# Late weight slots over the tensors given up first, q normalised as its own step, key and value transposes in two steps

**Profile.** One profiled execution on the slowest core, in us unless ns is written; L12 is line 12 of the kernel. 1 busy time (PEld: TensorE's weight loads), 2 busy tenths in 40 slices (PEclk: granted clock), 3 DMA queues, 4 the chain that ended last, 5 costly groups with the idle time before them and its releaser, 6 DMA issues.

```text
span 431.1 us, 10835 instructions; the slowest of 8 cores (426.2 to 431.1 us)
## 1 busy us (share of the span) xinstructions
PE 389.8 (90%) x4586; PEld 288.2 (67%) x4586; DVE 214.2 (50%) x537; ACT 178.6 (41%) x370; POOL 131.0 (30%) x152
## 2 busy tenths in 40 slices
PE   2999999989886988997789999998899999999994
PEld 2777786768664676645578778675666767676773
DVE  0387889865865354733385712212211456655201
ACT  4655577888722554264824435052202211111021
POOL 1255497873421111107446994100000000000000
PEclk9999999999996899998999999999979999999998
DMA  7996514041001102289613674799999999999901
GB/s 196 292 322 214 197 49 146 2 146 49 2 3 54 53 10 77 83 261 309 240 49 114 181 243 129 220 326 305 333 340 336 306 333 324 337 305 336 327 31 36
DMA packets 23995, 82.08 MB, mean 190 GB/s; under 512 B 3270, under 2 KB 4326, under 8 KB 23820
## 3 DMA queue, kind: packets, MB, share of 16 engines
q1 hardware_dynamic: 22950, 78.56, 57.1%
q0 software_dynamic: 784, 2.82, 1.8%
q10 hardware_dynamic: 214, 0.03, 0.0%
HBM read 78.50 MB, written 2.89 MB: 189 GB/s over the span
## 4 chain that ended last, share of the span: by engine, by line
PE 68%; DVE 11%; POOL 6%; ACT 6%; issue 5%; DMA 3%; ACTq 0%; SPq 0%; DVEq 0%; POOLq 0%
PE pg L811 53%; PE pm L811 10%; POOL t_WL L2185 3%; DMA t_more_raw<-in_weights_dram 2%; PE pg L920 1%; POOL t_lev L2196 1%; DMA t_kvT<-in_x_dram 1%; ACT t_tmp L1782 1%; DVE t_XL L1274 1%; ACT L1782 1%; PE pm L1097 1%; DVE pg L1322 1%; ACT t_WH L1782 1%; DVE t_past L1261 1%; DVE t_past L1263 1%
## 5 line engine op out<-in xcount | busy, mean ns | idle before, releaser
L2185 POOL TENSOR_TENSOR t_WL<-t_raw,t_WH 128x512 fp32r<-128x512 f32 (+1 forms) x30 | 54.4, 1828 | 39.3 <-ACT t_WH L1782 39.0
L811 PE MATMUL pg<-t_XH,t_WH 128*128 128x512 f32 (+1 forms) x120 | 50.1, 418 | 2.3 <-POOL t_WL L2185 1.3
L811 PE MATMUL pg<-t_WH,t_XH 128*128 128x512 f32 x128 | 44.6, 411 | 3.6 <-DVE t_Kn L1291 2.2
L811 PE MATMUL pg<-t_XL,t_WH 128*128 128x512 f32 (+1 forms) x120 | 47.2, 394 | 0.0
L811 PE MATMUL pg<-t_XH,t_WL 128*128 128x512 f32 x112 | 43.9, 392 | 0.0
L2346 POOL TENSOR_TENSOR t_yrow<-t_x_pk,t_w_final 128x384 f32<-128x384 f32 x1 | 1.0, 997 | 136.4 <-ACT t_yrow L1782 136.4
L811 PE MATMUL pg<-t_more_raw,t_xw 128*32 128x128 f32 (+1 forms) x624 | 38.9, 311 | 0.0
L1782 ACT ACT_TABLE_LOAD x27 | 34.6, 1283 | 1.7 <-PEq L2473 1.3
L811 PEld LDWEIGHTS pg<-t_more_raw,t_xw 128*32 128x32 f32 (+1 forms) x624 | 25.1, 119 | 9.8 <-issue 3.8
L811 PEld LDWEIGHTS pg<-t_WH,t_XH 128*128 128x128 f32 x128 | 24.2, 189 | 10.6 <-issue 3.0
L811 PEld LDWEIGHTS pg<-t_XH,t_WH 128*128 128x128 f32 (+1 forms) x120 | 22.0, 183 | 10.5 <-DVE t_XL L1274 2.9
(11 more groups left out here) (330 smaller groups left out, 754.8 us busy)
## 6 DMA issues: line engine op xcount, KB each, us to landing
t_raw<-in_weights_dram SPq DMA_DIRECT2D x52, 512.0 KB, 4.9
t_more_raw<-in_weights_dram SPq DMA_DIRECT2D x43, 512.0 KB, 18.6
t_last_raw<-in_weights_dram SPq DMA_DIRECT2D x39, 512.0 KB, 19.4
t_kvT<-in_x_dram SPq DMA_DIRECT2D x4, 512.0 KB, 7.9
t_tmp<-in_mem_prompt_dram SPq DMA_DIRECT2D x1, 1024.0 KB, 11.9
t_memT<-in_mem_cols_dram SPq DMA_DIRECT2D x1, 1024.0 KB, 14.2
t_Kn<-in_cache_mem_k_dram SPq DMA_DIRECT2D x1, 1024.0 KB, 6.6
t_Vn<-in_cache_mem_v_dram SPq DMA_DIRECT2D x1, 1024.0 KB, 6.6
```

Of the source, the lines that this page charges most:

```text
L811: return pe.matmul(out, lhsT, rhs, start=start, stop=stop, skip_group_check=within)
L2185: q = pool.tensor_tensor(low_of(n)[:, m], buffer(n)[:, m], high_of(n)[:, m].bitcast(F32), ALU.subtract)
```

**Timings so far.**

| what | value |
|---|---|
| time, median of 3 runs (range) | 433.71 us (432.03 to 441.49) |
| the profiled execution's own time | 433.1 us |
| its span on the slowest core | 431.1 us (the cores: 426.2 to 431.1) |
| PE busy | 389.8 us (90%) |
| DVE, ACT, POOL busy | 214.2, 178.6, 131.0 us |
| chain that ended last, PE's share | 68% (L811, the weight products: 63%) |
| DMA, HBM read | 78.50 MB |

**Task.**

```python
def layer(x, mem_k, mem_v, ...):
    mix = mixing_block(rmsnorm(x, norm_mix), ...)      # gated DeltaNet, RG-LRU, HGRN2, then w_out
    x = x + mix
    x = x + memory_cross_attention(rmsnorm(x, norm_attn), mem_k, mem_v, w_q, w_o)
    f, conv_new = conv_ffn(rmsnorm(x, norm_ffn), conv, w_up, conv_w, conv_b, w_down)
    return x + f

def memory_kv(mem, norm_mem, w_k, w_v):
    mn = rmsnorm(mem, norm_mem)
    return mn @ w_k, mn @ w_v                          # 256 x 1024 each

# inside mixing_block, for the gated DeltaNet (4 heads of 128):
q = l2norm(q) * (DK_A ** -0.5)
k = l2norm(k)
o_a, a_s_new = gated_delta_rule(q, k, v, g, beta, a_s)  # chunks in order, a state from one to the next
```

**Modification.** The 27 buffers of late slots are laid over other tensors, and `last_raw` is gone: memT (2), cvT (1), kvT (4), LT (2), XL (4), `raw` (4), W (6), XH (4), and the ring goes in this order. The queue waits, for a buffer's first use, for the last reader of the tensor below it. The product of q with its inverse norm on VectorE is a step of its own, `l2q`, eleven items later in the list. The step R of a tile, which transposed keys and values of both head pairs, becomes R (pair 0) and Q (pair 1).

```diff
--- before.py
+++ after.py
@@ -133,19 +133,24 @@
 
 
 
-OVER_XL, OVER_W, LAST_RAW = 4, 2 * HL, 13
-MORE_RAW = OVER_XL + OVER_W
+OVER = {"XL": 4, "W": 2 * HL, "memT": 2, "cvT": 1, "kvT": 4, "LT": 2, "XH": 4}
+HOME = {}
+for _x, _many in OVER.items():
+    HOME[_x] = list(range(RAW + sum(map(len, HOME.values())), RAW + sum(map(len, HOME.values())) + _many))
+MORE_RAW = sum(OVER.values())
+OWNER = {_i: _x for _x in HOME for _i in HOME[_x]}
 FIRST_MEM = FIRST_SLOT[G_OF[("w_k", 0)]]
-assert (FIRST_LATE - FIRST_MEM) % (RAW + OVER_XL) == 0
+MEM_RING = HOME["XL"] + [(FIRST_MEM + _i) % RAW for _i in range(RAW)]
+LATE_RING = HOME["memT"] + HOME["cvT"] + HOME["kvT"] + HOME["LT"] + MEM_RING + HOME["W"] + HOME["XH"]
+assert (FIRST_LATE - FIRST_MEM) % len(MEM_RING) == 0 and len(LATE_RING) == RAW + MORE_RAW
 BUFFER, USED_BEFORE, _last_use = {}, {}, {}
 for _n in range(len(SLOTS)):
-    _m = (_n - FIRST_MEM) % (RAW + OVER_XL) if _n < FIRST_LATE else (_n - FIRST_LATE) % (RAW + MORE_RAW + LAST_RAW)
     if _n < FIRST_MEM:
         BUFFER[_n] = _n % RAW
-    elif _m < OVER_XL:
-        BUFFER[_n] = RAW + _m
+    elif _n < FIRST_LATE:
+        BUFFER[_n] = MEM_RING[(_n - FIRST_MEM) % len(MEM_RING)]
     else:
-        BUFFER[_n] = (FIRST_MEM + _m) % RAW if _m < OVER_XL + RAW else _m
+        BUFFER[_n] = LATE_RING[(_n - FIRST_LATE) % len(LATE_RING)]
     USED_BEFORE[_n] = _last_use.get(BUFFER[_n])
     _last_use[BUFFER[_n]] = _n
 
@@ -206,11 +211,12 @@
             last = f"I{half}{ph}"
     for c in range(TILES):
         own = int(c == OWN)
-        first = ("I0Y6", "K3") if c == 0 else ((("l2", 4),) if own else ())
-        task(f"R{c}", both("gdn", c, "rows"), 0.9, 1.6, first, (f"V{c - 1}",) if c else ())
-        task(f"S{c}", both("gdn", c, "ks"), 0.9 + 0.9 * own, 1.2 + 1.4 * own, (f"O{c - 1}",) if c else (), (f"R{c}",))
+        first = ("I0Y6", "K3") if c == 0 else ((("l2q",),) if own else ())
+        task(f"R{c}", [("gdn", c, 0, "rows")], 0.45, 1.6, first, (f"V{c - 1}",) if c else ())
+        task(f"Q{c}", [("gdn", c, 1, "rows")], 0.45, 1.6, (f"R{c}",))
+        task(f"S{c}", both("gdn", c, "ks"), 0.9 + 0.9 * own, 1.2 + 1.4 * own, (f"O{c - 1}",) if c else (), (f"Q{c}",))
         task(f"V{c}", both("gdn", c, "vnew"), 0.9, 1.0, (f"S{c}",) + (("I1Y6",) if c == HALF else ()))
-        task(f"O{c}", both("gdn", c, "o"), 0.9 + 1.8 * own, 1.2 + 1.2 * own, (f"V{c}",), (f"R{c + 1}",) if c < OWN else ())
+        task(f"O{c}", both("gdn", c, "o"), 0.9 + 1.8 * own, 1.2 + 1.2 * own, (f"V{c}",), (f"Q{c + 1}",) if c < OWN else ())
     last, z = ("hg_prep", 4), (("post", G_OF[("bg_cq", 0)]), "I1Y6")
     for c in range(TILES):
         for ph in hg_phases(c):
@@ -310,7 +316,7 @@
     fill += [("tap", g, 2)] + bg[6:7] + [("tap", g, 3)] + bg[7:] + turned("bg_cq")[0]
     fill += z[:2] + turned("bg_cq")[1][:1] + take[0] + z[2:3] + [("post", g)] + turned("bg_cq")[1][1:] + z[3:5] + [("l2sq", 4), ("rg_y",)] + z[5:]
     fill += turned("z")[0] + cg[:4] + turned("z")[1][:1] + cg[4:] + turned("c_g")[0] + wk[:2] + turned("c_g")[1][:1] + wk[2:4] + take[1] + take[2]
-    fill += turned("z")[1][1:] + turned("c_g")[1][1:] + wk[4:6] + [("l2", 4)] + wk[6:] + [("post", G_OF[("w_k", 0)])]
+    fill += turned("z")[1][1:] + turned("c_g")[1][1:] + wk[4:6] + [("l2", 4)] + wk[6:17] + [("l2q",)] + wk[17:] + [("post", G_OF[("w_k", 0)])]
     fill += narrow("w_k", 1) + narrow("w_v", 0) + parts("w_v", 1)
 
     fill.append(("post", G_OF[("w_v", 1)]))
@@ -417,8 +423,6 @@
         tails = sb("tails", [P, 32])
 
 
-        memT = sb("memT", [P, KC, N_MEM])
-
         XO = sb("XO", [P, KC, N])
         Kn = sb("Kn", [P, 2, D])
         Vn = sb("Vn", [P, 2, D])
@@ -437,20 +441,21 @@
         XL = sb("XL", [P, KC, L], F32R, into=mix_ctx)
         WH = sb("WH", [P, HL, KC * P], F32R, into=mix_ctx)
         WL = sb("WL", [P, HL, KC * P], F32R, into=mix_ctx)
+        memT = sb("memT", [P, KC, N_MEM], into=mix_ctx)
+        cvT = sb("cvT", [P, 2, L], into=mix_ctx)
+        kvT = sb("kvT", [P, 8, L], into=mix_ctx)
+        LT = sb("LT", [P, TILES * HEADS, P], into=mix_ctx)
         XH = sb("XH", [P, KC, L], F32R, into=mix_ctx)
         MH, ML = (XH[:, 4 * i:4 * i + 4, :].rearrange("p k n -> p (k n)").rearrange("p (k n) -> p k n", k=KC) for i in range(2))
-        kvT = sb("kvT", [P, 8, L], into=mix_ctx)
         zT = sb("zT", [P, HEADS, N], into=mix_ctx)
         xbT = sb("xbT", [P, 2, L], into=mix_ctx)
         ckT = sb("ckT", [P, 2, L], into=mix_ctx)
         cbT = sb("cbT", [P, 2, L], into=mix_ctx)
-        cvT = sb("cvT", [P, 2, L], into=mix_ctx)
         cgT = sb("cgT", [P, 2, N], into=mix_ctx)
         pre_m = sb("pre_m", [P, 2, L + PRE], into=mix_ctx)
         NT = 12
         tmp = sb("tmp", [P, NT, 512], into=mix_ctx)
         Sa = sb("Sa", [P, 2, 512], into=mix_ctx)
-        LT = sb("LT", [P, TILES * HEADS, P], into=mix_ctx)
         gv = sb("gv", [P, 7, TILES * HEADS], into=mix_ctx)
         gv8 = gv[:, 5:7, :].rearrange("p a b -> p (a b)")
         hE = sb("hE", [P, 2, P], into=mix_ctx)
@@ -486,7 +491,6 @@
         rows_f = sb("rows_f", [P, 2, PACK], into=late_ctx)
         f_tail = sb("f_tail", [P, FB, 4, HALO], into=late_ctx)
 
-        last_raw = sb("last_raw", [P, LAST_RAW, KC * P], into=late_ctx)
         rows_a = sb("rows_a", [P, 2, PACK], into=late_ctx)
         ug = sb("ug", [P, 2, 2, KEEP], into=late_ctx)
         uv = sb("uv", [P, 2, 2, KEEP], into=late_ctx)
@@ -586,7 +590,7 @@
         def buffer(n):
 
             i = BUFFER[n]
-            return raw[:, i, :] if i < RAW else more_raw[:, i - RAW, :] if i < RAW + MORE_RAW else last_raw[:, i - RAW - MORE_RAW, :]
+            return raw[:, i, :] if i < RAW else more_raw[:, i - RAW, :]
 
         def loaded(n):
 
@@ -636,7 +640,7 @@
         own_loaded = sem("own_loaded")
         keys_loaded = sem("keys_loaded")
         values_loaded = sem("values_loaded")
-        w_loaded = [sem(f"w_loaded{i}") for i in range(RAW + MORE_RAW + LAST_RAW)]
+        w_loaded = [sem(f"w_loaded{i}") for i in range(RAW + MORE_RAW)]
         stored, states_stored, mem_stored = sem("stored"), sem("states_stored"), sem("mem_stored")
         w_high = sem("w_high")
         w_low = sem("w_low")
@@ -757,6 +761,21 @@
 
         @block.sync
         def _(sp):
+            def given_up(owner):
+
+                if owner == "XL":
+                    sp.wait_ge(slot_done, LAST_SLOT[G_OF[("c_i", 1)]] + 1)
+                    sp.wait_ge(*own_pool.at(0, "own"))
+                elif owner == "memT":
+                    sp.wait_ge(*mems_pool.at(3, "lo"))
+                elif owner == "cvT":
+                    sp.wait_ge(*hg_pe.at(OWN, "v"))
+                elif owner in ("kvT", "LT"):
+                    for p in range(2):
+                        sp.wait_ge(*gdn_pe[p].at(f"V{OWN}", "ks" if owner == "kvT" else "vnew"))
+                else:
+                    sp.wait_ge(slot_done, FIRST_LATE)
+
             for n in range(len(SLOTS)):
                 for c in (2 * n, 2 * n + 1) if n < 2 else ():
                     sp.dma_start(x_nat[:, c, :], x[c * P:(c + 1) * P, :]).then_inc(x_loaded[c], 16)
@@ -781,16 +800,8 @@
                     sp.dma_start(to[:], src.rearrange("(c p) d -> p c d", p=P)).then_inc(loaded, 16)
                 if USED_BEFORE[n] is not None:
                     sp.wait_ge(*released(USED_BEFORE[n]))
-                elif RAW <= BUFFER[n] < RAW + OVER_XL:
-
-                    sp.wait_ge(slot_done, LAST_SLOT[G_OF[("c_i", 1)]] + 1)
-                    sp.wait_ge(*own_pool.at(0, "own"))
-                elif RAW <= BUFFER[n] < RAW + MORE_RAW:
-
-                    sp.wait_ge(slot_done, FIRST_LATE)
                 elif BUFFER[n] >= RAW:
-
-                    sp.wait_ge(*mo_act.at(0, "st"))
+                    given_up(OWNER[BUFFER[n]])
 
                 whole = K_OF[OUTS[SLOTS[n][0]][0]] * COLS[OUTS[SLOTS[n][0]][0]]
                 sp.dma_start(buffer(n)[:, 0:whole], weights[n, :, 0:whole]).then_inc(w_loaded[BUFFER[n]], 16)
@@ -1471,10 +1482,9 @@
                     o = kvT[:, 2 * i:2 * i + 2, :]
                     v.tensor_tensor(o, o, sums[:], ALU.mult).then_inc(*l2_dve.did(0, f"k{i}"))
 
-            def l2(n):
-                if n == 4:
-                    v.wait_ge(*l2_act.at(4, "exp"))
-                    v.tensor_tensor(l2_of(4), l2_of(4), rows_q[:], ALU.mult).then_inc(*l2_dve.did(0, "q"))
+            def l2q():
+                v.wait_ge(*l2_act.at(4, "exp"))
+                v.tensor_tensor(l2_of(4), l2_of(4), rows_q[:], ALU.mult).then_inc(*l2_dve.did(0, "q"))
 
             def exps():
 
@@ -1769,7 +1779,7 @@
                     v.tensor_copy(qT[:, 4 * h + 2 * x:4 * h + 2 * x + 2, 0:W], heads((DD, C)[x])[:, 0:2, 0:W]).then_inc(*at_dve.did(h, f"o{x}"))
 
             handlers = {"pasts": pasts, "x": x_, "split": split, "post": post,
-                        "gate_rows": gate_rows, "l2exp": l2exp, "l2": l2, "exps": exps,
```

(1 more changed line is left out.)

**Effect.** Change in run time: -1.2%.

The changed kernel takes 429.1 us in the median of 12 runs, against 434.5 us of the kernel before on the same chips. The ratio is 0.988 with a 95% interval of 0.985 to 0.991, so it is faster by 1.2%, some 5.1 us. Measured once more on another chip it came to 0.988 (0.986 to 0.990). The profiled execution has a span of 426.4 us on its slowest core.

What follows compares the result with a forecast made beforehand. The prediction took TensorE to bound the kernel where the change acts. Early loads 0 us and transposes' waits 5.4 us less 1.5 us gave some 4 us off 433.7 us: 429.8 us expected, range 425.5 to 434.

Steps and rivals of the forecast that it cites:

- That TensorE bounds the kernel and that moving 15 us of loads forward is worth 0 us by itself: Late stage: TensorE is busy for all 20.00 of each 20 us; some 15 us of transfers moved forward gain 0 us.
- That no wait for a weight slot is there: Late stage, 340 to 380 us: TensorE waits for vector and scalar results alone, with no wait for a weight slot listed.
- That the gain is the sum of the transposes' waits, 5.4 us, less 1.5 us given back: Mixer: four waits of the second head pair's transposes, 5.4 us, go; less 1.5 us, some 4 us gained.
- the step that priced its parts: Mixer: two transpose steps with weight products between fill most of the 5.4 us; q's later product removes the 2.8 us wait.
- That 1 to 2 us come back, because the last tile's chain starts later and GpSimd is nearly full: Mixer's end: about 1 to 2 us lost to the later last tile and GpSimd's weight splitting, 17.25 of 20 us busy.
- The way to the other side, a queue held up by later buffers: Later q delays last tile's buffers, the load queue and first output product: some 5 us, 437 us; no separate chance given.
- The way up, a clock kept at full speed in the first 200 us: First 200 us, granted clock 0.96 in the mean: filled waits keep full speed, 3 us more gained; no separate chance given.

**Why the prediction was right on the time and where a step failed.**

The main cause of the gain is the order of work on VectorE and TensorE between 150 and 240 us, with no change of buffers needed: the kernel before with its old buffers, q's product moved and the transposes in two steps took 431.8 us against 434.7 us (ratio 0.9925, 0.989 to 0.996), while the new places of the weight slots under the old order took 435.3 us against 434.7 us (1.001, 0.998 to 1.004). The whole change measured 0.988 (0.985 to 0.991). In the order before, VectorE stood 6.8 us in front of q's product with work for TensorE queued behind it.

**That TensorE bounds the kernel and that moving 15 us of loads forward is worth 0 us by itself: right.** The new buffers alone gave nothing, although they took the DMA engines from 0.59 to 0.99 of the time between 240 and 270 us on core 3. TensorE was busy for all 20.00 us of each 20 us from 340 to 400 us, before and after.

**That no wait for a weight slot is there: right, though it was read on one core.** On four other cores of the kernel before TensorE has one wait each in the late products, put down to "issue": 0.2, 0.4, 0.7 and, the longest, this one of core 6, in front of a product that reads a late slot:

```profile
402.88 2.38 PE L811 MATMUL pg<-t_last_raw,t_F 128*64 128x256 f32 x20 [1.49 <-issue]
```

It begins at 401.4 us, when that core's DMA engines had been busy 0.99 of the time since 380 us, so a late slot is the first suspicion. The slot had landed, though. The loads into these buffers were issued up to 374.2 us and landed at most 21.3 us later, by 395.5 us:

```profile
L796 SPq DMA_DIRECT2D t_last_raw<-in_weights_dram x13: 450/1465/3555, 353.6 to 374.2; - x13
...
DMA to landing us min/median/max: 18.5/19.5/21.3
```

What ended 1.5 us before TensorE went on is a load of instructions: 16 KB on the queue q8, from 400.0 to 401.4 us. On the other three cores the loads had landed over 1 us before the wait began. The last section has more on these waits. In two executions of the changed kernel no core has such a wait; with the loads late again under the new order two cores had 0.3 and 0.5 us, and with the order alone none had any. So these waits don't account for the 0.4% between the order alone (0.9925) and the whole change (0.988), whose intervals overlap; whether the early loads have a part in that stays open.

**That the gain is the sum of the transposes' waits, 5.4 us, less 1.5 us given back: the sum was near the measured 5.1 us, but the step that priced its parts failed.** In the changed kernel the transposes' waits went from 5.5 us to none in the mean over the cores, the waits for the evacuation of w_k's product rose from 2.0 to 3.1 us, and all waits from 150 to 275 us fell by 4.3 us. The prediction had most of the transposes' waits filled by the two steps and 2.8 us by the later q product. It so gave 2.6 us to the three waits of 0.9 us and 2.8 us to the one behind q.

With the transposes in two steps alone all of these waits went on core 3 and the kernel gained 1.3 us (0.997, 0.9945 to 0.9996, of 434.7 us), because 3.6 us of them came back as a wait for the evacuation of w_k's product, 2.2 to 5.8 us, with a lower granted clock behind it (0.92 from 200 to 240 us in the mean, 0.96 before). With q's product moved alone the transposes kept 3.4 us of waits and the kernel gained 3.0 us (0.993, 0.990 to 0.996), near the 2.8 us: the transposes' waits fell by 2.0 us and those for the evacuation by 1.3 us on core 3. Both together gained 3.3 us (0.9925, 0.989 to 0.996), so by the times it isn't shown that the two steps add anything to the moved product; by the waits they add 1.8 us (8.7 against 10.6 us in the mean). A delay of VectorE's queue was read as the wait of the one instruction that first ran into it, when others behind it shared it.

That the sum came out near the measured time may be in part luck: the granted clock from 200 to 240 us was higher in both profiles of the changed kernel (0.98 in the mean over the cores, 0.96 before, some 1 us of that stretch by an estimate), and the sum doesn't count it. With both changes of order and the old buffers it was 0.97. These are single executions, so how much of the gain is the clock isn't shown.

What VectorE stood for is plain in ScalarE's rows. This is the timeline of ScalarE on core 3 of the kernel before (start, duration):

```profile
206.09 1.28 ACT L1782 ACT_TABLE_LOAD   x1
...
208.62 1.28 ACT L1782 ACT_TABLE_LOAD   x1
209.91 0.60 ACT L1782 ACTIVATE t_rows_q<-pg 128x512 f32<-128x512 f32 x1
210.53 1.28 ACT L1782 ACT_TABLE_LOAD   x1
211.82 0.63 ACT L1782 ACTIVATE t_rows_q<-t_rows_q 128x512 f32<-128x512 f32 x1
```

and this VectorE's beside it:

```profile
205.41 0.32 DVE L1347 COPY t_cgT<-pg 128x160 f32<-128x160 f32 x1
212.49 0.69 DVE L1477 TENSOR_TENSOR t_qT<-t_qT,t_rows_q 128x512 f32<-128x512 f32 x1 [6.76 <-ACT t_rows_q L1782]
213.10 0.42 DVE L1642 TENSOR_TENSOR t_tmp<-pm,t_gv 128x256 f32<-128x256 f32 x1
```

Three table loads of 1.28 us lie between VectorE's last copy and the exponential. The transposes into the bank that L1642 empties had ended by 211.1 us, 2 us before L1642 began. Behind it VectorE has a backlog, nearly without a gap until 225 us, and the evacuation of w_k's first product is at its end, at 224.2 us; in the changed kernel that one starts at 212.1 us. The Trainium skill says in "PSUM — Partial Sum Buffer", in the section on engine and sequencer instructions, that the queues of ScalarE, VectorE and GpSimd are strictly first in, first out. The trace agrees: nothing passed the q product in 6.76 us. In the changed kernel ScalarE does the same three loads, from 203.5 to 209.2 us; VectorE does steps of HGRN2 in that time (L1732, L1710, L1702 and L1703), stands 1.9 us for GpSimd and only 1.6 us for q.

**That 1 to 2 us come back, because the last tile's chain starts later and GpSimd is nearly full: right in size, and only in part for these reasons.** On every core of the changed kernel one wait of 2.5 us stands in front of w_v's first product, from 233.5 to 236.0 us on core 3, for the evacuation of w_k's second product. VectorE is late for it because steps of the mixer's last tile stand before it in its order, with gaps of 1.4 and 0.7 us alone from 228 to 235 us. In front of the same product core 3 waits for 0.9 us in the kernel before, and also with either part alone, although with q's product moved alone the last tile's transposes start 6 us later (216.5 against 210.5 us). So the later start alone doesn't bring it; it comes with both parts together. GpSimd's share is smaller: TensorE's waits for the low parts of the weights (t_WL) from 150 to 275 us are none before, 0.3 us in the changed kernel and 1.2 us with q's product moved alone, in the mean over the cores. On core 3 GpSimd's busy time from 240 to 260 us fell from 17.25 to 13.35 us.

**The way to the other side, a queue held up by later buffers:** it didn't happen. The loads were earlier in every stretch from 200 to 260 us, not later.

**The way up, a clock kept at full speed in the first 200 us:** it didn't happen either, as the mean granted clock of that stretch on core 3 went from 0.96 to 0.95. It rose in the stretch behind, from 0.96 to 0.98 in the mean over the cores from 200 to 240 us.

**What to carry to other kernels.**

When an in-order engine stands in front of an instruction whose input is late, look at who is queued behind it. Its own idle line (6.8 us here) is more than can be had, and the wait of the first consumer (2.8 us) is a price only for moving the late instruction itself, which gained 3.0 us. Removing the consumers' waits with the stand left in place hands them to the next in the queue: 3.6 of 5.4 us came back. Loads brought forward give nothing while the engine that uses them is full and waits for none of them, however full the DMA engines look. And a statement that no wait is there has to be read on all cores, with a wait of unnamed cause held against the landing of the load before it is called a wait for it.

**What was not expected of the hardware.**

TensorE's granted clock falls in the attention stretch on some cores and not on others, in the same kernel and the same execution. From the first output product to the end, the six cores of the changed kernel's profile without such a fall take 155.9 to 156.0 us. Core 0 takes 159.3 us, with this row:

```profile
300.00:320.00 20.00, 18.50 (x225) 12.68 (x227) 3.99 (x9) 2.58 (x11) 0.00 (x0) 0.83 0.94 303
```

A mean clock of 0.83 over 20 us stands for some 7 us at 1.2 GHz in place of 2.4 GHz (an estimate from the mean), and the core is 3.4 us later for it. All cores have the same two waits for the softmax in front of it, 2.6 us in sum. In the kernel before five cores of eight had such a row (0.83 or 0.91), in the changed kernel's two profiled executions two and six, so it isn't the change's. It is also most of why the time from the first output product to the end was 1.3 us shorter in the first profile after: an execution with fewer such falls. Some 0.35 us of the 1.3 us are the four late waits of the kernel before, 2.8 us in sum over eight cores.

These late waits put down to "issue" fit TensorE's own instructions. They come in 16 KB pieces on the queue q8; for core 6 of the kernel before this is the row from 400 to 401.5 us:

```profile
q8 instruction: 1, 0.02, 5.8%
```

There are ten such waits behind 300 us in the eight profiles, of 0.2 to 1.5 us, and each ends 1.2 to 1.6 us after such a load has ended. The trace names no releaser, so this is argued from the times. The waits of the same name from 125 to 155 us, two to four on each core, 0.2 to 3.4 us each and 3.8 us in sum on core 3 of the kernel before, end 1.1 to 1.6 us after such a load too. No run here tried to remove them.

A table load of ScalarE takes 1.28 us in all of the rows above, and the next ACTIVATE starts 0.01 us behind it. The Trainium skill, in "ScalarE: Activation LUTs", in the section on what ACT_TABLE_LOAD costs, has the same 1283 ns for the load and adds about 1380 ns of drain for every switch. No gap of that size lies between the ACTIVATE that ends at 208.60 us and the one that starts at 209.91 us, so here the measurement decides: a switch costs 1.3 us between two activations.
